# Opening, end of the prefix and second norm of a layer reordered, with matmuls that nobody reads between them

**Profiler page.** The page is one execution under the profiler, slowest core; times in us unless marked ns, Lnnn a source line. Parts: engine busy times, 40 slices in busy tenths (PEclk is TensorE's granted clock), DMA queues, the critical chain, the costliest instruction groups (busy, mean ns, idle before and its releaser), DMA issues.

```text
span 542.1 us, 8419 instructions; the slowest of 8 cores (538.7 to 542.2 us)
## 1 busy us (share of the span) xinstructions
PE 469.7 (87%) x3200; PEld 433.3 (80%) x3200; DVE 400.7 (74%) x674; ACT 242.9 (45%) x467; POOL 134.0 (25%) x92
## 2 busy tenths in 40 slices
PE   1387699989999999993999884799999999999993
PEld 1286577768888998892988774799999999999992
DVE  2776167779779886797277577688889888888954
ACT  5253457736345556524285343343433434344334
POOL 2000001101001211110000124345546464554502
PEclk9997799989999999996899996999999999999998
DMA  8999679988767443331149293076565545652002
GB/s 216 337 326 319 219 218 319 339 257 265 234 193 219 141 152 118 113 116 60 39 122 313 67 288 123 18 216 182 189 197 172 195 160 192 185 184 98 2 0 77
DMA packets 27993, 97.30 MB, mean 180 GB/s; under 512 B 3361, under 2 KB 4658, under 8 KB 27698
## 3 DMA queue, kind: packets, MB, share of 16 engines
q1 hardware_dynamic: 27954, 96.78, 57.3%
HBM read 95.72 MB, written 1.05 MB: 179 GB/s over the span
## 4 chain that ended last, share of the span: by engine, by line
PE 75%; DVE 12%; ACT 5%; issue 3%; DMA 3%; SPq 1%; POOL 0%; DVEq 0%; ACTq 0%; POOLq 0%
PE ps L459 18%; PE ps L461 17%; PE ps L460 17%; PE ps L491 13%; DVE w_lo L1160 3%; DVE arena L1172 3%; DMA raw<-in_ada 3%; DVE arena L1260 1%; PE ps L709 1%; PE ps L521 1%; PE ps L522 1%; ACT w_hi L839 1%; PE ps L616 1%; PE ps L633 1%; SPq L366 1%
## 5 line engine op out<-in xcount | busy, mean ns | idle before, releaser
L1160 DVE TENSOR_TENSOR w_lo<-raw,w_hi 128x1024 fp32r<-128x1024 f32 x80 | 142.8, 1809 | 24.9 <-ACT w_hi L839 20.1
L459 PE MATMUL ps<-h_hi,w_hi 128*128 128x258 f32 x416 | 120.3, 289 | 12.1 <-DVE h_lo L1502 9.3
L461 PE MATMUL ps<-h_hi,w_lo 128*128 128x258 f32 x416 | 119.6, 287 | 0.0
L460 PE MATMUL ps<-h_lo,w_hi 128*128 128x258 f32 x416 | 119.2, 287 | 0.0
L459 PEld LDWEIGHTS ps<-h_hi,w_hi 128*128 128x128 f32 x416 | 80.7, 194 | 13.0 <-issue 9.6
L459 PE MATMUL ps<-km_hi,w_hi 128*128 128x256 f32 x288 | 86.9, 302 | 4.3 <-DVE w_lo L1160 3.7
L399 POOL TENSOR_TENSOR w_lo<-raw,w_hi 128x1024 fp32r<-128x1024 f32 x22 | 57.7, 2624 | 103.5 <-ACT w_hi L839 103.5
L460 PE MATMUL ps<-km_lo,w_hi 128*128 128x256 f32 x288 | 82.5, 287 | 0.0
L461 PE MATMUL ps<-km_hi,w_lo 128*128 128x256 f32 x288 | 82.4, 286 | 0.0
L839 ACT ACTIVATE w_hi<-raw 128x1024 fp32r<-128x1024 f32 x80 | 81.4, 1044 | 0.3 <-DMA raw<-in_xt 0.3
L461 PEld LDWEIGHTS ps<-h_hi,w_lo 128*128 128x128 f32 x416 | 81.1, 195 | 0.0
(11 more groups left out here) (184 smaller groups left out, 701.1 us busy)
## 6 DMA issues: line engine op xcount, KB each, us to landing
raw<-in_ada SPq DMA_DIRECT2D x48, 512.0 KB, 9.7
raw<-in_wup SPq DMA_DIRECT2D x44, 512.0 KB, 4.4
raw<-in_win SPq DMA_DIRECT2D x24, 512.0 KB, 5.4
raw<-in_wdown SPq DMA_DIRECT2D x22, 512.0 KB, 3.6
raw<-in_xt SPq DMA_DIRECT2D x14, 512.0 KB, 5.5
raw<-in_xp SPq DMA_DIRECT2D x14, 512.0 KB, 5.9
raw<-in_wout SPq DMA_DIRECT2D x8, 512.0 KB, 4.9
resid<-in_xw SPq DMA_DIRECT2D x1, 1152.0 KB, 21.3
```

The costliest lines, as they stand in the source:

```text
L459: mm(dst, wh, xh, start=start, stop=False)
L460: mm(dst, wh, xl, start=False, stop=False)
L461: return mm(dst, wl, xh, start=False, stop=stop)
L1160: V.tensor_tensor(w_lo[SLOT[s]][:, 0:n], raw_of(SLABS[s])[:, 0:n], w_hi[SLOT[s]][:, 0:n].bitcast(F32), ALU.subtract).then_inc(sem["lo_dve" ...
```

**Starting point.**

| | before |
|---|---|
| time, median of 3 runs (lowest to highest) | 546.75 us (544.33 to 567.94) |
| profiled execution: its own time, span of its slowest core | 545.52 us, 542.2 us |
| spans of the 8 cores | 538.7 to 542.2 us |
| TensorE (PE) matmul busy | 469.7 us, 87% of the span |
| VectorE (DVE) busy | 400.7 us, 74% |
| ScalarE (ACT), GpSimd (POOL) busy | 242.9 us, 134.0 us |
| moved by DMA | 97.30 MB, mean 180 GB/s |
| chain of work that ended last | PE 75%, DVE 12%, ACT 5%, issue 3%, DMA 3% |

**Task.**

```python
mod = c_act @ ada_w[l] + ada_b[l]                  # 6 x 1024: shift, scale, gate of two sub-layers
sh1, sc1, gt1, sh2, sc2, gt2 = jnp.split(mod, N_MOD, axis=-1)
h = modulate(rms_norm(x, norm1_g[l]), sh1, sc1)
proj = h @ w_in[l]
q, k, v, g_out, a_lr, u = jnp.split(proj, SPLITS, axis=-1)
log_a = jax.nn.log_sigmoid((a_lr @ w_alpha[l] + b_alpha[l]).astype(jnp.float32)) / GATE_NORMALIZER
o = gla_chunked(q, k, v, log_a)                    # S_t = diag(exp(log_a_t)) S_(t-1) + k_t^T v_t, 4 heads
o = rms_norm(o, gla_norm_g[l]) * jax.nn.silu(g_out)
u = u_val * jax.nn.sigmoid(u_gate)
u = causal_depthwise_conv(u, conf_dw_w[l], conf_dw_b[l])      # width 31
u = jax.nn.silu(group_norm_tokenwise(u, conf_gn_g[l], conf_gn_b[l]))
u = u @ conf_pw_w[l] + conf_pw_b[l]
x = x + gt1 * (jnp.concatenate([o, u], axis=-1) @ w_out[l])
h = modulate(rms_norm(x, norm2_g[l]), sh2, sc2)
z = causal_depthwise_conv(h @ w_up[l], ffn_dw_w[l], ffn_dw_b[l])   # width 3, 2 x 2816 columns
z_gate, z_val = jnp.split(z, 2, axis=-1)
x = x + gt2 * ((jax.nn.silu(z_gate) * z_val) @ w_down[l])
return rms_norm(x, final_g)
```

**Patch.** In the opening the loads of the adaLN rows and of the window come sooner against prefix tiles 1 to 4, the sum of squares of the window goes between the sixth and the seventh step of the first key product, and the keys of prefix tile 4 go behind the first window projection. The shares of the adaLN rows per turn are spread over 12 turns. At the end of the prefix the last gate projection, the chunk states and the window's local outputs change places. Before the second norm the adaLN rows 44 to 47 and the splits of four output slabs go ahead of the sums, the splits of the first gate and value slab go from GpSimd to ScalarE and VectorE, and the last load of the log and exp tables moves ahead of the final squares and a Silu that nobody reads is added behind the second norm. `keep_busy` issues matmuls whose result nobody reads: 12 in the opening, 5 at the second norm. Cut to its core:

```diff
-ADA_A_TURN = (4, 4, 4, 3, 3, 2, 2, 2)
-STREAM = [("ada", 8), ("xt", 0), ("ada", 9), ("ada", 10), ("ada", 11), ("xt", 1)] + [("ada", m) for m in range(12, 16)]
-STREAM += [("xt", 2)] + [("ada", m) for m in range(4)] + [("xt", 3)] + [("ada", m) for m in range(4, 8)] + [("x", 0), ("xt", 4)]
-_ada = list(range(16, 40))
+ADA_A_TURN = (4, 3, 3, 3, 3, 3, 3, 2, 0, 1, 1, 1, 1, 0)
+STREAM = [("ada", 8), ("ada", 9), ("xt", 0)] + [("ada", m) for m in range(10, 16)] + [("xt", 1), ("ada", 0), ("ada", 1)]
+STREAM += [("xt", 2), ("ada", 2), ("ada", 3), ("xt", 3)] + [("ada", m) for m in range(4, 8)] + [("x", 0)]
+_ada = list(range(16, 44))
 for _n in range(NPRE):
     if EARLY <= _n + 1 < NPRE:
         STREAM.append(("xt", _n + 1))
     STREAM.append(PLACE_A[_n])
+    if _n == 0:
+        STREAM.append(("xt", EARLY - 1))
     if _n + 1 < NPRE:
         STREAM.append(("x", _n + 1))
     if _n in PLACE_B:
         STREAM.append(PLACE_B[_n])
-    if _n < len(ADA_A_TURN):
-        STREAM += [("ada", m) for m in _ada[:ADA_A_TURN[_n]]]
-        _ada = _ada[ADA_A_TURN[_n]:]
-STREAM += [("out", i) for i in range(4)] + [("vagain", i) for i in range(4)] + [("ada", 40 + i) for i in range(4)]
-STREAM += [("pw", i) for i in range(4)]
-for _i in range(4):
-    STREAM += [("out", 4 + _i), ("ada", 44 + _i)]
+    STREAM += [("ada", m) for m in _ada[:ADA_A_TURN[_n]]]
+    _ada = _ada[ADA_A_TURN[_n]:]
+STREAM += [("out", i) for i in range(4)] + [("vagain", i) for i in range(4)] + [("pw", i) for i in range(4)]
+STREAM += [("out", 4), ("out", 5)] + [("ada", 44 + i) for i in range(4)] + [("out", 6), ("out", 7)]
 STREAM += SLABS[NPS + 8:]
 ENTRY = {n: e for e, n in enumerate(STREAM)}
...
+    if _n[0] in ("gate", "val") and _n[1] > 1:
         HI[_s], LO[_s] = ("pool", "dve") if _n[0] == "gate" else ("act", "pool")
...
+for _i in (2, 3):
+    BANK["cent", _i] = BANK["var", _i] = 2 + _i
+    OVER["cent", _i], OVER["var", _i] = None, ("cent", _i)
 _then = [("out", i) for i in range(4)] + [(n, i) for i in range(HT) for n in ("gate", "val")] + [("ms3", 0)]
 HELD[4], HELD[5] = ("first", 0), ("first", 1)
...
             load(vec[:, 0:VEC["later"]], a["vec"][:, 0:VEC["later"]], "vec_in")
             for e, name in enumerate(STREAM):
-                if e == 2:
+                if e == 3:
                     load(wk.rearrange("p k n -> p (k n)"), a["wk"], "wk_in")
                 if e >= NR:
                     old = STREAM[e - NR]
@@ -364,9 +366,9 @@
                        "down": "wdown", "a": "wa"}.get(kind, "win")
                 row = {"q": i, "k": 2 + i, "v": 4 + i, "vagain": 4 + i, "g": 8 + i, "uv": 12 + i, "ug": 16 + i, "val": HT + i}.get(kind, i)
                 sp.dma_start(raw[e % NR][:, 0:n], a[src][row]).then_inc(raw_in[e % NR], 16)
-                if name == ("xt", 2):
+                if name == ("ada", 13):
                     load(resid.rearrange("p k t -> p (k t)"), a["xw"], "xw_in")
-                if name == ("x", 0):
+                if name == ("xt", 3):
                     load(alpha[:, :], a["alpha"], "alpha_in")
...
+
+            def keep_busy(bank, count):
+
+                for _ in range(count):
+                    mm(bank[:, 0:OWN], ones[:, :], resid[:, 0, HALO:W], start=True, stop=True)
...
 
             pe.wait_ge(*lo_done(SLAB["xt", 0]))
             for k in range(KD):
+                if k == 6:
+                    pe.wait_ge(sem["c_row_ready"], 2)
+                    for j in range(KD):
+                        pe.wait_ge(sem["sqw_done"], j + 1)
+                        last = mm(ps[7][:, 0:W], ones[:, :], hx[:, j, :], start=(j == 0), stop=(j == KD - 1))
+                    last.then_inc(sem["msw_done"], 1)
                 pe.wait_ge(sem["wk_lo_done"], k + 1)
                 last = key_part(0, k)
             last.then_inc(sem["a_done"], 1)
-            prefix_ka(1)
-            prefix_ka(2)
-            pe.wait_ge(sem["c_row_ready"], 2)
-            for j in range(KD):
-                pe.wait_ge(sem["sqw_done"], j + 1)
-                last = mm(ps[7][:, 0:W], ones[:, :], hx[:, j, :], start=(j == 0), stop=(j == KD - 1))
-            last.then_inc(sem["msw_done"], 1)
-            prefix_ka(3)
+            for n in range(1, EARLY - 1):
+                prefix_ka(n)
             for k in range(KD):
                 last = shift_bias(k)
-            last.then_inc(sem["bias_done"], 1)
-            prefix_ka(4)
+                if k == KD - 1:
+                    last.then_inc(sem["bias_done"], 1)
+                if k >= 2:
+                    keep_busy(ps[5], 2)
 
             pe.wait_ge(sem["h_masked"], 1)
             for n in range(NPRE + 2):
+                if n == NPRE:
+                    own(PLACE_A[n - 1])
                 if n < EARLY:
                     own(PLACE_A[n])
                 elif n < NPRE:
                     prefix_ka(n)
+                if n == 0:
+                    prefix_ka(EARLY - 1)
+                    own(PLACE_B[n])
                 if 1 <= n <= NPRE:
                     prefix_decay(n - 1)
-                if EARLY <= n < NPRE:
+                if EARLY <= n < NPRE - 1:
                     own(PLACE_A[n])
                 if n == NPRE:
                     chunk_states(2)
                 if n == NPRE + 1:
 
-                    for head in range(HEADS):
-                        own_outputs(head)
                     pe.wait_ge(sem["acck"], NPRE + 1)
                     pe.wait_ge(*free_bank(("ksum", 0)))
                     mm(rot(("ksum", 0), 256), ones[:, :], acck[:, :], start=True, stop=True).then_inc(sem["k1_done"], 1)
                 if n >= 2:
                     prefix_state(n - 2, 0, 4)
+                if n == NPRE - 1:
+                    chunk_states(0)
+                    chunk_states(1)
...
+            own_outputs(0)
             centred(2)
             centred(3)
+            own_outputs(1)
+            own_outputs(2)
+            variance(2)
+            variance(3)
+            own_outputs(3)
 
             def first_state(i):
 
                 pe.wait_ge(*arrived(("vagain", i)))
+                if i % 2 == 0:
+                    pe.wait_ge(sem["gn_ln"], 3 + i // 2)
                 wv = raw_of(("vagain", i))[:, :].rearrange("p (k n) -> p k n", n=P)
                 for k in range(KD):
...
+
+            keep_busy(ps[1], 5)
 
             def down(ht):
...
             act.wait_ge(sem["wk_in"], 16)
             for k in range(KD):
+                if k == 6:
+                    act.wait_ge(sem["xw_in"], 16)
+                    for j in range(KD):
+                        A(hx[:, j, :], resid[:, j, :], ACT.Square).then_inc(sem["sqw_done"], 1)
                 act.wait_ge(sem["scale1_ready"], k + 1)
                 A(wk_hi[:, k, :], wk[:, k, :], ACT.Copy, scale=scale1[:, k:k + 1]).then_inc(sem["wk_hi_done"], 1)
-                if k == 4:
-                    splits(2)
+                if k == 6:
+                    act.wait_ge(sem["msw_done"], 1)
+                    rstd(rstd_b[:, :], ps[7][:, 0:W], "lnw_done", "rstdw", 0, 1.0 / D)
+            splits(2)
+            shift_spread(0)
+            splits(3)
+            shift_spread(1)
             keys_out(0)
-            splits(3)
-            act.wait_ge(sem["xw_in"], 16)
-            for j in range(KD):
-                A(hx[:, j, :], resid[:, j, :], ACT.Square).then_inc(sem["sqw_done"], 1)
+            shift_spread(2)
+            splits(4)
+            shift_spread(3)
+            for k in range(3):
+                window_shifted(k)
             keys_out(1)
-            for k in range(4):
+            shift_spread(4)
+            shift_spread(5)
+            for k in range(3, 6):
+                window_shifted(k)
+            keys_out(2)
+            token_stats(0)
+            for k in (6, 7):
                 shift_spread(k)
-            act.wait_ge(sem["msw_done"], 1)
-            rstd(rstd_b[:, :], ps[7][:, 0:W], "lnw_done", "rstdw", 0, 1.0 / D)
-            splits(4)
-            keys_out(2)
-            for k in range(4, KD):
-                shift_spread(k)
-                window_shifted(k - 4)
-            keys_out(3)
-            token_stats(0)
+                window_shifted(k)
             act.wait_ge(sem["bias_done"], 1)
             A(bias[:, :], ps[7][:, 0:NKA], ACT.Copy).then_inc(sem["bias_ready"], 1)
-            for k in range(4, KD):
-                window_shifted(k)
             A(mod[:, 0:KD], shb[:, :, 0], ACT.Copy).then_inc(sem["shb_ready"], 1)
-            splits(5)
-            keys_out(4)
...
+                if n == NPRE:
+                    gate_in(3)
                 if 1 <= n <= NPRE:
...
             pw_out(3)
+            splits(SLAB["out", 6])
             for m in range(KD):
-                splits(SLAB["out", m] + 4)
                 act.wait_ge(sem["y_added"], m + 1)
                 A(hx[:, m, 0:OUTW], resid[:, m, W0:W], ACT.Square).then_inc(sem["sq2"], 1)
-            splits(SLAB["gate", 0] + 4)
+                if m < KD - 1:
```

(169 more changed lines are left out.)

**Predicted.** The prediction took TensorE to bound the kernel and summed 8 us in the opening, 5 at the prefix end, 3 at the second norm and 0.5 in the tail: 16.5 us off 545.5, so 529 us, range 518 to 540.

**Outcome.** New time over old: 0.9639, so faster.

The changed kernel took 534.7 us in the median of 4 runs (524.66 to 543.62); four runs of the kernel before have a median of 546.12 us. Against the kernel before the ratio is 0.9639, with a 95% interval of 0.9567 to 0.9711: faster by 3.6%. The profiled execution took 524.66 us where it had been 545.52; the spans of its 8 cores are 520.1 to 522.4 us.

The account below looks back on a forecast made before the run.

Parts of the forecast that it names:

- The opening: Start of the kernel: sooner adaLN and window loads and moved tile 4 keys remove most split waits; 8 us, about 2 clock.
- the opening waits 11.1 us for splits of prefix tiles: Opening: TensorE waits 11.1 us in three waits for splits VectorE does between adaLN rows and the window's norm.
- the 12 matmuls cost about nothing: Opening: the 12 matmuls without a reader lie where TensorE waits for shifts, so they cost about nothing.
- the turns give back to the loads: First turns: they partly give back the opening's gain to the loads, with DMA engines at 1.01 in 90 to 110 us.
- End of the prefix: End of the prefix: the last gate projection fills the 6.8 us wait for the chunk state, states made ahead; 5 us.
- Second norm: Around the second norm: the clock is kept and the adaLN rows no longer lie between the sums; 3 us.
- is a chain of VectorE and ScalarE that the change leaves: Second norm: TensorE's 9.3 us wait for the normed window is such a chain and stays.
- The clock is kept: Second norm: the change keeps TensorE's granted clock, 0.83 over 40 us before; part of the 3 us there.
- The tail: End of the kernel: the earlier table load gains 0.5 us.

**Why the forecast held in its total and missed in its parts.**

The time fell from 545.5 to 524.7 us in the profiled executions, and to 0.9639 of what it was (0.9567 to 0.9711) over the comparable runs. The main cause is that three pieces of work in VectorE's and GpSimd's queues no longer hold TensorE up: a chunk state behind the convolution's taps, the split of a weight slab that GpSimd had a part in, and the split of the mixer's first down slab. The mean span of a core fell by 20.2 us (541.4 to 521.2), of which 8.4 at the end of the prefix, where TensorE's order changed too, 6.3 at the gap of the second norm and 6.7 in the channel mixer; the output product and the sums took 1.3 us more. The opening gave nothing. The prediction, 529 us, summed other parts.

- **The opening, forecast to gain 8 us: 0 us.** The first window projection starts 7.7 us earlier (59.9 for 67.6 us), but turn 8 stands at 180.7 us in both kernels. With the 12 extra matmuls left out it starts at 56.2 us, 11.4 earlier; 3.0 of that are prefix tile 4's key product, which only moved behind the projection (24 matmuls at 0.125 us), so the opening itself won 8.4. Up to turn 8 the turns took 4.4 us of it back, and 3.9 were left (176.8 for 180.7 us); the 12 matmuls cost these.
- **That the opening waits 11.1 us for splits of prefix tiles was a misreading.** Of these three waits two lie in the opening, 8.5 us together; the third, 2.6 us, stands in the output product at 308 us. The waits for these splits in the opening fell to 2.8 us.
- **The step "the 12 matmuls cost about nothing" failed.** Without them the cores spanned 517.4 us instead of 521.2, and the clock stayed at full speed all the same from 48 to 66 us, where they had stood. The waits into which they were put were 1.5 us long, the matmuls 5.2.
- **That the turns give back to the loads finds no support in the trace.** The DMA engines were at 0.99 in 70 to 80 us and 1.01 in 80 to 90 us, but at 0.75 in 90 to 110 us, no longer at 1.01, and none of the waits of TensorE, VectorE and ScalarE between 60 and 181 us names a load. TensorE's new waits there are for VectorE: 3.1 us for keys and 4.3 us for the reading of the queries. VectorE in turn stood 20.4 us in eight waits for ScalarE's logarithm of the decay, where it had been 4.5 us in two; the change puts adaLN rows and taps behind that wait. That this is what takes the 4.4 us was not tried.
- **End of the prefix, forecast 5 us: 8.4 us.** The mechanism as the prediction put it, a projection that fills the wait for the chunk state, is half of it: with that order on TensorE and the states 0 to 2 made earlier, the stretch got 3.5 us longer, since the wait, 6.7 us, moved to chunk state 3. Only with state 3 ahead of the convolution's taps on VectorE did it get shorter, 10.3 us less than before and 13.8 less than with TensorE's order alone. What the 13.8 us have beyond the wait of 6.7 is put down to the clock: it was 0.50 in the 10 us of work behind that wait, and 1.00 in the same stretch with both orders changed. The Trainium skill ("PSUM — Partial Sum Buffer", Engine vs sequencer instructions) says that the queues of ScalarE, VectorE and GpSimd are strictly first in, first out; the traces agree: state 3 needed none of the taps and ran behind 13 of them.
- **Second norm, forecast 3 us: 5.1 us from the output product up to the mixer.** The step that failed is that the wait of 9.3 us "is a chain of VectorE and ScalarE that the change leaves". For 5.8 us of it the norm's factor was ready and VectorE stood at the split of a weight slab: it waited for GpSimd, which stood behind the norm's edge, and then took 3.35 us for the split. With that split given to ScalarE and VectorE, and nothing else changed, the gap fell from 9.3 to 3.0 us and the span by 7.5. The prediction read the wait by its last releaser, VectorE's rest of h, and did not follow VectorE's own wait one step back. "The clock is kept" did not hold either: it fell to 0.50 behind a new wait of 4.6 us ahead of the sums, and the 5 extra matmuls brought it back.
- **The channel mixer, not in the sum beyond the clock: 6.7 us.** 2.3 us of them are the 5 matmuls at the norm: without them the granted clock was 0.71 in 318 to 324 us, where it was 0.97. The other 4.4 are the split of the first down slab (of the mixer's last product) one step earlier: added to the kernel before together with the new assignment of the gate and value splits, that condition took TensorE's wait of 3.7 us away and shortened the mixer from 199.1 to 194.6 us.
- **The tail, forecast 0.5 us: 0.** The earlier table load won nothing: from the last sums to the end it takes 10.4 us in both kernels.

So the total came out near by luck: an 8 us gain that did not come was made up by 12 us that the prediction did not see. Open stays how the turns take back 4.4 us of the opening's gain: the trace names the waits, and no run took them away.

**What to carry to other kernels.**

When an engine waits for a result, ask what that result's engine was doing just before; here most of a 9.3 us wait for VectorE was GpSimd's place in a queue, and one condition took 6.3 us of it away. A gap filled on one engine moves to the next result in the same queue, so order the producer's queue with it: the projection alone lost 3.5 us, with VectorE's order it won 10.3. Matmuls that only keep TensorE busy paid where the clock had dropped and the next wait was longer than they were (5 of them won 2.3 us), and cost what they were longer than the waits where it had not (12 of them, 5.2 us in waits of 1.5, lost 3.7 us).

**What the runs showed of the hardware.**

A VectorE instruction with two operands in SBUF took much longer beside a GpSimd one. In the kernel before, an addition of 128x258 took 2.34 us (0.42 us for the same line just before) and ended 0.3 us after GpSimd's subtraction that had begun first; a slab split took 3.35 us where 1.21 was usual, beside a GpSimd subtraction of 2.34. The Trainium skill ("SBUF — State Buffer", SBUF: two separate sides) says that a VectorE instruction with two inputs in SBUF and a GpSimd one that reads SBUF need a shared pair of ports, that the one that starts first has it for the whole instruction, and that the other one blocks. These two rows agree with it: 2.34 is 0.42 plus about what was left of GpSimd's 2.37, and 3.35 is 1.21 plus most of 2.34.

TensorE's granted clock dropped to 0.50, that is 1.2 GHz, where the wait of 4.6 us ahead of the second norm's sums ended, and it stayed full, at 2.4 GHz, over the opening's waits of 0.3 to 0.6 us. The Trainium skill ("TensorE: Matmul & The Clock Gate", Part 1: The HAM clock gate (the "warmup" mystery)) says that the clock has these two levels and that idle time takes it to the lower one. The windows agree: 1.00 from 310 to 314 us, 0.74 in 314 to 316 and 0.50 in 316 to 318 us, where the value between is read as a window that holds both levels.
